# A hybrid diffusion backbone step: chunk 0's rows by one-hot products, and another close of the expert stage

## The chip, the cores and the metric

One core of a Trainium2 chip runs the whole kernel in one launch. The metric is device time in microseconds (us); the median of three runs is what a change is judged by. One further execution was profiled, and all rows below are from it.

## The reference

Two layers work on 384 tokens (128 of a prompt, 256 latent) of 1024 channels, all in fp32. In each layer a token mixer (pooling, differential attention, convolution) adds to x, a layer norm follows, and then a mixture of 32 experts: a router picks one of four groups for each token and two of that group's eight experts.

```python
g_logits = t @ router_grp + router_grp_b
g_w, g_idx = lax.top_k(softmax(g_logits), 1)
e_sel = (t @ router_exp + router_exp_b), of the chosen group
top_v, top_i = lax.top_k(e_sel, 2)
w = g_w * softmax(top_v)
h = silu(t @ w_gate[e]) * (t @ w_up[e])
y = sum over the two experts of w * (h @ w_down[e])
x = layer_norm(ALPHA * x + gate2 * y)
```

Only the two chosen experts count for a token, so the kernel gathers each expert's tokens.

## The kernel before

A *chunk* is up to 64 tokens of one expert, with that expert's weights (gate, up, down, 1 MB each). Chunks 0 to 30 are experts 0 to 30 in a fixed order; a loop of at least two turns in the middle (after chunk 19) takes expert 31 and whatever an expert has beyond 64 tokens. The engines run side by side, each through its own list in program order, and wait for each other by counted semaphores (`signal(...)`, `wait(sig, l, n)`).

**SP** (block.sync) issues the weights. `load_chunk(i)` (L615) waits until the slot is free and issues gate (L605), up (L607) and down (L612). There are six slots; chunks 0 to 4 are loaded ahead while the mixer still runs. Chunk 5 goes into a slot that overlaps the u tiles: its gate and up wait (L629 to L632) for the last turn of the u rows, for the three stores of the u rows and for chunk 0's rows; its down waits for the late places to be turned. Chunk 6 and later wait for the product that used the slot last. At a layer's end SP waits for the y loads (L671) and issues the next layer's modulation weights (L554), then its projection weights (L543).

**GpSimd** stores the u rows to DRAM (L735), and when the row indices are there it fetches each chunk's rows by indirect DMA (L743, four buffers), puts each chunk's y rows (L748), loads the y pairs at the end (L810), and then the next layer's lambda (L704).

**PE** does the router (L1146: for each of 8 k and 3 token tiles a product with the u tile as the weights and 36 router columns moving, and three for the bias), turns the u rows (L1164), counts ranks (L1170, L1172) and sums the codes from which VectorE makes the row indices (L1178), turns the late places (L1236), and then goes from chunk to chunk: turn the rows (L1196), gate and up (L1188, two halves in column pairs), turn h (L1259), down (L1203, two halves in column pairs).

**The late chunks.** Chunks 29 and 30 (PUT = 29) are not put to DRAM. `down_stacked` (L1208) lays each into 64 rows of two banks, ScalarE copies them to `ystack` (L1526), and `late_products` (L1305) puts them into token order by products with the one-hot `late_place`; L1316 adds the y pairs. VectorE has multiplied and added those (L2003, L2004).

**The norm** (`layer_norm(1)`): VectorE makes z tile by tile (L1793), PE sums each of the eight tiles by a product with ones (L1100), VectorE centres (L1808), ScalarE squares (L1476), PE sums again (L1110), and so on to the next layer's first projection (L923). In the gaps PE does the next layer's modulation products (L844).

**ScalarE** makes six of the eight u tiles (L1352), copies the u rows (L1501), the late places (L1517) and each chunk's y (L1533), and does the silu (L1508). **VectorE** does the routing (L1857 to L1902), the weights and late places (L1911 to L1929), the loop's tables (L1931 to L1936), and the copies between (L1941, L1946, L1950).

## Time and profile before

| what | value |
|---|---|
| median of 3 runs | 1070.59 us (1068.01 to 1070.65) |
| profiled execution, own time | 1068.11 us |
| its span, first to last instruction | 1066.3 us |
| mean granted TensorE clock | 0.958 |
| PE busy | 927.1 us (87%) |
| PE's weight loads busy | 562.7 us (53%) |
| VectorE, ScalarE, GpSimd busy | 370.2, 241.6, 178.1 us |
| HBM | 324 GB/s over the span |

The engines are PE (TensorE's products), PEld (its weight loads), DVE (VectorE), ACT (ScalarE), POOL (GpSimd) and SP; a "q" behind a name is the engine's sequencer. A line number is that of the kernel before. In fp32 each product in the source is two MATMUL instructions, a transpose one. In a timeline row stand the start (us), the time (us), engine, line, operation, tiles, partitions x elements and the count; in brackets the idle time ahead of it and what ended that.

### The profile page before, as it was taken

Reading aid. Unit: us, or ns where it says so; the run is one execution under the profiler, and the core shown is the slowest. Engines: PE = TensorE matmul, PEld = TensorE weight load, DVE = VectorE, ACT = ScalarE, POOL = GpSimd, SP = SyncE. Lnnn points to the kernel's source line nnn. Section 1 sums busy time; section 2 is a strip of 40 time slices with the busy share of each in tenths; the row PEclk is TensorE's granted clock in tenths of the full one; section 3 lists DMA queues with packets and bytes.
Section 4 is the critical chain, followed back from the end, with each engine's and each line's share of the span. In section 5 each row is a group of like instructions: output and inputs, shape, how many; then the busy total and the mean of one; then the engine's idle time right before and its main releaser. Section 6 shows DMA issues by size and latency. Waiting matters only on the chain.

```text
span 1066.3 us, 15005 instructions
## 1 busy us (share of the span) xinstructions
PE 927.1 (87%) x5778; PEld 562.7 (53%) x5778; DVE 370.2 (35%) x907; ACT 241.6 (23%) x578; POOL 178.1 (17%) x214
## 2 busy tenths in 40 slices
PE   5999999995889988878999998999598888887786
PEld 4655455563555554443555645556455555454344
DVE  0188551254111111113427855224521111121135
ACT  2210365051111111111230035604311111111104
POOL 3200000003333322221020000000323333322100
PEclk9999999986999999999999998998599999999997
DMA  9993271398999999996995306219799999899951
GB/s 317 379 380 130 78 296 42 115 370 305 412 413 414 411 413 412 410 411 246 407 373 192 119 26 269 121 39 371 309 400 412 414 412 412 331 415 411 413 218 60
DMA packets 80901, 321.95 MB, mean 302 GB/s; under 512 B 13358, under 2 KB 25990, under 8 KB 57536
## 3 DMA queue, kind: packets, MB, share of 16 engines
q1 hardware_dynamic: 66016, 295.72, 70.1%
q0 software_dynamic: 14816, 25.29, 6.6%
q8 instruction: 46, 0.75, 0.3%
q14 instruction: 23, 0.19, 0.0%
HBM read 321.46 MB, written 23.59 MB: 324 GB/s over the span
## 4 chain that ended last, share of the span: by engine, by line
PE 64%; SPq 18%; DMA 8%; ACT 5%; DVE 3%; issue 2%; POOLq 0%; ACTq 0%; DVEq 0%
PE ps L1188 13%; PE ps L923 11%; PE ps L1137 8%; SPq L605 6%; PE ps L1203 6%; SPq L612 6%; SPq L607 6%; DMA ring<-in_w_up 4%; PE ps L926 4%; PE ps L888 3%; PE ps L844 3%; DMA u_rows<-room 2%; PE ps L1146 2%; PE ps L1196 1%; ACT room L1476 1%
## 5 line engine op out<-in xcount | busy, mean ns | idle before, releaser
L1188 PE MATMUL ps<-ring,tail 128*64 128x256 f32 x1536 | 181.7, 388 | 14.8 <-DMA ring<-in_w_up 10.0
L1188 PEld LDWEIGHTS ps<-ring,tail 128*64 128x64 f32 x1536 | 125.8, 140 | 81.3 <-issue 25.6
L1946 DVE TENSOR_TENSOR room<-room,ps 128x128 f32<-128x128 f32 x68 | 19.5, 287 | 367.9 <-ACT room L1508 367.9
L923 PE MATMUL ps<-room,ring 128*128 128x384 f32 x352 | 118.1, 492 | 2.0 <-ACT room L1352 2.0
L748 POOL DMA_INDIRECT y_pairs<-tail,row_idx x58 | 58.3, 1004 | 285.7 <-ACT tail L1533 285.7
L923 PEld LDWEIGHTS ps<-room,ring 128*128 128x128 f32 x352 | 67.3, 192 | 46.1 <-issue 3.4
L1203 PE MATMUL ps<-ring,krow 128*64 128x512 f32 x352 | 85.2, 601 | 2.9 <-issue 1.6
L1188 PE MATMUL ps<-room,tail 128*64 128x256 f32 x640 | 73.1, 380 | 5.2 <-DMA room<-in_w_up 5.2
L1533 ACT ACTIVATE tail<-ps 128x512 f32<-128x512 f32 x58 | 34.6, 597 | 181.1 <-PE ps L1203 181.1
L743 POOL DMA_INDIRECT room<-u_rows,row_idx x66 | 68.0, 1030 | 42.6 <-issue 41.3
L1508 ACT ACTIVATE room<-ps 128x128 f32<-128x128 f32 x68 | 18.9, 278 | 226.4 <-PE ps L1188 226.4
L1188 PEld LDWEIGHTS ps<-room,tail 128*64 128x64 f32 x640 | 52.6, 137 | 31.1 <-DMA room<-in_w_up 8.7
L1661 DVE SCALAR_TENSOR_TENSOR room<-room,dw 128x414 f32<-128x414 f32 x118 | 67.7, 645 | 0.0
L1137 PE MATMUL ps<-room,ring 128*128 128x384 f32 x192 | 62.6, 486 | 0.0
L1941 DVE COPY tail<-ps 128x512 f32<-128x512 f32 x72 | 49.6, 691 | 26.0 <-PE ps L1196 18.0
L1259 PE MATMUL ps<-cst,room 128*128 128x128 f32 x62 | 20.4, 328 | 41.8 <-DVE room L1946 41.6
L1196 PE MATMUL ps<-cst,room 128*128 128x128 f32 x288 | 44.4, 279 | 8.6 <-DMA room<-u_rows,row_idx 6.5
L1137 PEld LDWEIGHTS ps<-room,ring 128*128 128x128 f32 x192 | 36.3, 190 | 24.9
L735 POOL DMA_DIRECT2D u_rows<-room x6 | 3.2, 535 | 253.6 <-ACT room L1501 253.6
L1259 PEld LDWEIGHTS ps<-cst,room 128*128 128x128 f32 x62 | 8.6, 139 | 69.5 <-DVE room L1946 69.5
L1203 PEld LDWEIGHTS ps<-ring,krow 128*64 128x64 f32 x352 | 25.1, 136 | 34.2 <-issue 34.2
L926 PE MATMUL ps<-ring,room 128*128 128x512 f32 x96 | 42.4, 594 | 0.0
(284 smaller groups left out, 1106.4 us busy)
## 6 DMA issues: line engine op xcount, KB each, us to landing
ring<-in_w_gate SPq DMA_DIRECT2D x48, 1024.0 KB, 16.9
ring<-in_w_up SPq DMA_DIRECT2D x48, 1024.0 KB, 23.4
ring<-in_w_down SPq DMA_DIRECT2D x48, 1024.0 KB, 24.0
ring<-in_w_mod SPq DMA_DIRECT2D x10, 3072.0 KB, 11.4
room<-in_w_gate SPq DMA_DIRECT2D x20, 1024.0 KB, 16.1
room<-in_w_up SPq DMA_DIRECT2D x20, 1024.0 KB, 21.0
room<-in_w_down SPq DMA_DIRECT2D x20, 1024.0 KB, 22.3
ring<-in_w_in SPq DMA_DIRECT2D x8, 1536.0 KB, 17.4
```

The source lines that it names most:

```text
L605: sp.dma_start(gate_w[s], g["w_gate"][l:l + 1, e].rearrange("o a (p k) f -> p (o a k) f", k=KD)).then_inc(sig.sem, 16)
L607: sp.dma_start(up_w[s], g["w_up"][l:l + 1, e].rearrange("o a (p k) f -> p (o a k) f", k=KD)).then_inc(sig.sem, 16)
L612: sp.dma_start(down_w[s], g["w_down"][l:l + 1, e].rearrange("o a (k p) n -> p (o a k) n", p=P)).then_inc(sig.sem, 16)
L743: pool.indirect_dma_start(rows, None, u_rows, bass.IndirectOffsetOnAxis(ap=idx, axis=0), bounds_check=2 * T - 1, oob_is_err=False).then_in ...
L748: pool.indirect_dma_start(y_pairs, bass.IndirectOffsetOnAxis(ap=idx, axis=0), rows, None, bounds_check=4 * T - 1, oob_is_err=False).then_i ...
L923: last = mm(ps[:, bank, 0:T], slot[s][:, k, c:c + P], uT[:, k, :], start=(k == 0), stop=(k == KD - 1))
L926: last = mm(ps[:, bank, 0:AW], uT[:, k, rows * P:(rows + 1) * P], slot[s][:, k, c:c + AW], start=(k == 0), stop=(k == KD - 1))
L1137: last = mm(ps[:, m % 4, 0:T], wt, mixT[:, k, :], start=(k == 0), stop=(k == KD - 1))
L1188: last = mm(ps[W * half:W * (half + 1), b, 0:2 * P].rearrange("p (j f) -> p j f", j=2), xc[:, b, k, :], gate_up_w[s][:, :, k, half * P:(ha ...
L1196: last = tr(ps[:, 5 + b, c * P:(c + 1) * P], rows[:, c * P:(c + 1) * P], ident)
L1203: last = mm(ps[W * half:W * (half + 1), 3 + b, :], hT[:, b, f * W:(f + 1) * W], down_w[s][:, f, half * 512:(half + 1) * 512], start=(f == ...
L1661: conv_own.append(own.add(v.scalar_tensor_tensor(cacc[:, c, :], src, wt, cacc[:, c, :], ALU.mult, ALU.add)))
```

## The change

The router's products are turned round: the router's 36 columns are the weights and 384 tokens move, so that eight products give the logits transposed; ScalarE adds the bias while copying, and three transposes bring them back. Chunk 0's rows are no longer fetched: VectorE makes a one-hot of chunk 0's places (two more steps ahead of the codes), and PE multiplies it with the u rows in SBUF, after eight filler products whose result nobody reads; ScalarE copies the rows to a y buffer, from which PE turns them. GpSimd's first fetch is chunk 1's. SP loads chunk 5's gate and up as soon as the u rows are turned, and ScalarE waits for the u stores ahead of chunk 0's silu. The loop's tables are made after chunk 0's copy. At the close the last chunk's gate and up weights come in two halves of four k each; chunks 29 and 30 use the plain `down`; the late places are made for both halves of the rows, and the late products go by chunk and by 64-row halves, three of them ahead of the wait for the last copy; GpSimd adds z tiles 0 to 3, and PE's ones-products take tiles 4, 5, 6, that sum, and 7.

```diff
@@ sync
-                def load_gate_up(s, e, sig):
+                def load_gate_up(s, e, sig, ks=slice(0, KD)):
...
                     elif i == 5:
-                        wait(urow_turned, l, 6)
-                        wait(u_stored, l, NT)
-                        wait(xg_loaded[XBUF_OF[0]], l, 1, alone=True)
+                        wait(urow_turned, l, 6, alone=True)
...
-                    load_gate_up(s, slice(i, i + 1), gate_up_loaded[s])
+                    if i < NS - 1:
+                        load_gate_up(s, slice(i, i + 1), gate_up_loaded[s])
+                    else:
+                        load_gate_up(s, slice(i, i + 1), gate_up_loaded[s], slice(0, h2))
+                        load_gate_up(s, slice(i, i + 1), last_half_loaded, slice(h2, KD))
@@ gpsimd
-                for i in range(XBUFS):
+                for i in range(1, XBUFS):
                     fetch_chunk(i)
...
+                for m in range(1, 4):
+                    wait(z_ready, l, KD + m + 1)
+                    if m > 1:
+                        wait(z2_sums, l, m - 1)
+                    nc.gpsimd.tensor_tensor(ln_t[:, 0, :], xT[:, 0, :] if m == 1 else ln_t[:, 0, :], xT[:, m, :],
+                                            ALU.add).then_inc(z2_sums.sem, 1)
@@ tensor
-                        for m in range(KD):
-                            wait(z_ready, l, KD + m + 1)
-                            last = mm(ps[:, 0, 0:T], C["ones"], xT[:, m, :], start=(m == 0), stop=(m == KD - 1))
+                        for m in (4, 5, 6, 0, 7):
+                            if m:
+                                wait(z_ready, l, KD + m + 1)
+                            else:
+                                wait(z2_sums, l, 3)
+                            last = mm(ps[:, 0, 0:T], C["ones"], xT[:, m, :] if m else ln_t[:, 0, :], start=(m == 4), stop=(m == KD - 1))
...
-                for k in (*range(U_ACT - 1), *range(U_ACT, KD), U_ACT - 1):
-                    u_tile(1, k)
-                    for t in range(NT):
-                        last = logits(t, uT[:, k, t * P:(t + 1) * P], router_w[:, k, :], False, k == U_ACT - 1)
+                for k in range(KD):
+                    u_tile(1, k)
+                    last = mm(ps[0:NG + NE, 6, 0:T], router_w[:, k, :], uT[:, k, :], start=(k == 0), stop=(k == KD - 1))
+                last.then_inc(logits_T.sem, 1)
+                wait(logits_copied, l, 1, alone=True)
+                for t in range(NT):
+                    last = tr(ps[:, 5, t * (NG + NE):(t + 1) * (NG + NE)], lgT[:, t * P:(t + 1) * P],
+                              ident[0:NG + NE, 0:NG + NE])
...
+                for n in range(FILL):
+                    mm(ps[:, 4, 0:T], C["ones"], xT[:, 0, :], start=True, stop=True)
                 wait(routed, l, 2)
+                wait(urow_ready, l, 6)
+                for t in range(NT):
+                    for half in range(2):
+                        last = mm(ps[W * half:W * (half + 1), 6, :], first_hot[:, t, :], urow[:, t, half * 512:(half + 1) * 512],
+                                  start=(t == 0), stop=(t == NT - 1), tile_position=(0, W * half))
+                last.then_inc(counted.sem, 1)
+                wait(routed, l, 3)
...
+                        if last_chunk and k == KD // 2:
+                            wait(last_half_loaded, l, 1)
...
+                def first_x():
+                    wait(logits_copied, l, 2)
+                    turn_x(0, yrow[:, 1, :], x_turned)
...
-                    for t in range(NT):
-                        last = tr(ps[:, 3, t * P:(t + 1) * P], late_rows[:, t, :], ident)
+                    for c in range(2):
+                        for t in range(NT):
+                            for half in range(2):
+                                last = mm(ps[W * half:W * (half + 1), 3 + c, t * P:(t + 1) * P],
+                                          late_rows[:, t, c * W:(c + 1) * W], ident, start=True, stop=True,
+                                          tile_position=(0, W * half), skip_group_check=True)
...
-                        wait(y_rows, l, i if i >= PUT else i - 1)
+                        wait(y_rows, l, i - 1)
-                        if i >= PUT:
-                            down_stacked(b, i - PUT, s, down_done)
-                        else:
-                            down(b, s, down_done)
+                        down(b, s, down_done)
...
-                def late_products(m):
-                    mm(ps[:, m, 0:T], ystack[:, m * P:(m + 1) * P], late_place, start=True, stop=False,
-                       skip_group_check=True)
+                def late_products(c, m):
+                    for half in range(2):
+                        r = slice(W * half, W * (half + 1))
+                        mm(ps[:, m + 4 * half, 0:T], ystack[r, c, m * P:(m + 1) * P], late_place[r, c, :],
+                           start=(c == 0), stop=False, tile_position=(W * half, 0), skip_group_check=True)
+                wait(y_rows, l, PUT + 1)
+                for m in range(3):
+                    late_products(0, m)
                 wait(y_rows, l, NS)
-                for m in range(KD):
-                    late_products(m)
+                late_products(0, 3)
+                for m in range(4):
+                    late_products(1, m)
@@ scalar
+                wait(logits_T, l, 1)
+                fn(lgT, ps[0:NG + NE, 6, 0:T], ID, bias=router_b[:]).then_inc(logits_copied.sem, 1)
...
+                wait(counted, l, 2)
+                fn(yrow[:, 1, :], ps[:, 6, :], ID).then_inc(logits_copied.sem, 1)
...
-                fn(late_place, ps[:, 3, 0:T], ID).then_inc(late_ready.sem, 1)
+                fn(late_place, ps[:, 3:5, 0:T], ID).then_inc(late_ready.sem, 1)
...
+                    if not first:
+                        wait(u_stored, l, NT)
                     main_silu(first)
...
                         if i >= PUT:
-                            r_ = slice(W * (i - PUT), W * (i - PUT + 1))
-                            fn(ystack[r_, :].rearrange("q (h n) -> q h n", h=2), ps[r_, 3:5, :], ID).then_inc(y_rows.sem, 1)
+                            fn(ystack[:, i - PUT, :], ps[:, 3 + i % 2, :], ID).then_inc(y_rows.sem, 1)
@@ vector
+                step(v.tensor_tensor(first_wide, hot[:, :, 0:W], bl(own_chunk[:, :, 0:1].rearrange("p i c -> p (i c)"), SIX, W), ALU.mult))
+                v.tensor_tensor(first_hot, first_wide[:, 0:NT], first_wide[:, NT:], ALU.add).then_inc(routed.sem, 1)
                 own.add(v.tensor_tensor(codes[:, :, 0:CHUNKS], own_chunk, bl(C["tok"], SIX, CHUNKS), ALU.mult))
...
+                v.tensor_tensor(late_rows, late_wide[:, 0:NT], late_wide[:, NT:], ALU.add).then_inc(late_hot.sem, 1)
-                wait(counted, l, 2)
+                wait(counted, l, 3)
```

## Rows read from the trace of the kernel before

**Rows 1.** The page's slices: DMA share in 40 equal slices, in tenths.

```profile
DMA  9993271398999999996995306219799999899951
```

**Rows 2.** Chain of waits in order of time: start us, us, what.

```profile
241.77 10.53 DMA u_rows<-room
253.30 2.85 DMA room<-u_rows,row_idx
258.13 5.88 PE ps L1188 x32
265.61 1.94 PE ps L1203 x8
267.55 3.47 PE ps L1188 x32
...
332.63 3.14 SPq L605
```

**Rows 3.** Timeline of the head of layer 0's expert stage.

```profile
224.56 5.37 ACT L1352 ACTIVATE room<-xT,modT 128x128 f32<-128x128 f32 x12 [2.17 <-DVE xT L1820]
...
226.28 8.48 PE L1146 MATMUL ps<-router_w,room 128*128 128x36 f32 x48
...
247.17 2.87 PE L1178 MATMUL ps<-room 128*128 128x94 f32 x12 [5.88 <-DVE room L1902]
...
251.31 0.55 DVE L1929 TENSOR_TENSOR room<-room 128x384 f32<-128x384 f32 x1
...
256.19 1.11 PE L1196 MATMUL ps<-cst,room 128*128 128x128 f32 x4 [3.32 <-DMA room<-u_rows,row_idx]
256.29 0.33 SPq L605 DMA_DIRECT2D room<-in_w_gate  x1
...
264.07 0.33 SPq L605 DMA_DIRECT2D ring<-in_w_gate  x1
```

**Rows 4.** Windows: stretch, us, five engines' busy us, granted clock, DMA share, GB/s.

```profile
228.00:229.00 1.00, 1.00 (x9) 1.00 (x9) 1.00 (x5) 1.00 (x4) 0.00 (x0) 0.74 0.95 389
...
242.00:243.00 1.00, 0.00 (x0) 0.00 (x0) 0.92 (x5) 0.85 (x3) 0.30 (x1) 0.57 0.97 360
...
262.00:263.00 1.00, 1.00 (x10) 0.72 (x8) 0.00 (x0) 0.00 (x0) 0.70 (x2) 0.69 1.06 414
```

**Rows 5.** Timeline of the close of layer 1's expert stage.

```profile
1026.42 3.62 PE L1212 MATMUL ps<-ring,krow 128*64 128x512 f32 x8 [0.43 <-issue]
...
1031.15 5.43 PE L1307 MATMUL ps<-room 128*128 128x384 f32 x16 [1.11 <-ACT room L1526]
1031.22 0.75 DVE L2003 TENSOR_SCALAR room<-room,r 128x1024 f32<-128x1024 f32 x1 [0.37 <-DMA room<-y_pairs]
1032.01 1.28 DVE L2004 SCALAR_TENSOR_TENSOR room<-room,r 128x1024 f32<-128x1024 f32 x1
...
1036.41 5.52 PE L1316 MATMUL ps<-cst,room 128*128 128x128 f32 x48
1037.38 5.40 DVE L1793 SCALAR_TENSOR_TENSOR xT<-ps,modT,xT 128x128 f32<-128x128 f32 x16 [4.09 <-PE ps L1316]
...
1041.77 5.33 PE L1100 MATMUL ps<-xT,cst 128*128 128x384 f32 x16
```

**Rows 6.** DMA issues within 996.3 to 996.6, layer 1's chunk 30: median us to landing.

```profile
ring<-in_w_up SPq DMA_DIRECT2D x1, 1024.0 KB, 24.4
```

**Rows 7.** The modulation weights' tile, 480 to 560: issues, and us to landing.

```profile
L554 SPq DMA_DIRECT2D ring<-in_w_mod x3: 378/440/441, 504.1 to 505.1; - x3
...
DMA to landing us min/median/max: 11.3/18.2/22.7
```

**Rows 8.** Timeline between the layers.

```profile
527.97 4.50 PE L844 MATMUL ps<-ring,sT 128*32 128x512 f32 x40
...
535.87 9.57 PE L923 MATMUL ps<-room,ring 128*128 128x384 f32 x24 [2.02 <-ACT room L1352]
```

More of the change, by code:

```diff
@@ L93 @@
 U_ACT, U_DVE = 6, 2
+FILL = 8
 PP = 8
@@ L422, in build @@
         u_stored = signal("u_rows_stored", NT, 16)
-        xg_loaded = [signal(f"chunk_x_rows{b}", XBUF_OF.count(b), 16) for b in range(XBUFS)]
+        xg_loaded = [signal(f"chunk_x_rows{b}", XBUF_OF[1:].count(b), 16) for b in range(XBUFS)]
         x_turned = signal("chunk_x_turned", NS, credit=XBUFS)
@@ L1143, in _ @@
                 wait(rt_loaded, l, 4)
-                def logits(t, lhs, rhs, first, end):
-                    return mm(ps[:, 6, t * (NG + NE):(t + 1) * (NG + NE)], lhs, rhs, start=first, stop=end,
-                              skip_group_check=True)
-                for t in range(NT):
-                    logits(t, C["ones"][0:1, :], router_b[:], t == 0, False)
-                for k in (*range(U_ACT - 1), *range(U_ACT, KD), U_ACT - 1):
-                    u_tile(1, k)
-                    for t in range(NT):
-                        last = logits(t, uT[:, k, t * P:(t + 1) * P], router_w[:, k, :], False, k == U_ACT - 1)
+                for k in range(KD):
[3 more added lines that the diff above has]
+                wait(logits_copied, l, 1, alone=True)
+                for t in range(NT):
+                    last = tr(ps[:, 5, t * (NG + NE):(t + 1) * (NG + NE)], lgT[:, t * P:(t + 1) * P],
+                              ident[0:NG + NE, 0:NG + NE])
                 last.then_inc(logits_ready.sem, 1)
@@ L1179, in _, with gate_up @@
                 last.then_inc(counted.sem, 1)
-                wait(urow_ready, l, 6)
-                wait(idx_ready, l, 1)
-                def gate_up(b, s, sig):
+                def gate_up(b, s, sig, last_chunk=False):
                     for k in range(KD):
+                        if last_chunk and k == KD // 2:
+                            wait(last_half_loaded, l, 1)
                         for half in range(2):
@@ L1206, in down @@
                     last.then_inc(sig.sem, 1)
-                def down_stacked(b, c, s, sig):
-                    for f in range(2):
-                        for half in range(2):
-                            last = mm(ps[W * c:W * (c + 1), 3 + half, :], hT[:, b, f * W:(f + 1) * W],
-                                      down_w[s][:, f, half * 512:(half + 1) * 512],
-                                      start=(f == 0), stop=(f == 1), tile_position=(0, W * c))
-                    last.then_inc(sig.sem, 1)
                 def main_x(i):
@@ L1245, in main_chunks @@
                 def main_chunks(first, end):
-                    if first == 0:
-                        late_places()
-                    main_x(first)
-                    if first:
-                        main_x(first + 1)
-                    main_gate_up(first)
-                    if not first:
+                    if first:
+                        main_x(first)
+                        main_x(first + 1)
+                        main_gate_up(first)
+                    else:
+                        late_places()
+                        first_x()
+                        main_gate_up(first)
                         main_x(first + 1)
@@ L1928, in _ @@
                 v.tensor_scalar(row_idx[:], code_big, C["row"], None, ALU.add).then_inc(idx_ready.sem, 1)
-                v.tensor_tensor(late_rows, late_wide[:, 0:NT], late_wide[:, NT:], ALU.add).then_inc(late_hot.sem, 1)
-                own.add(v.tensor_scalar(extra_tab[:, 0:1], C["chunk"][0:1, 0:1], float(NS), None, ALU.add))
-                own.add(v.tensor_scalar(extra_tab[:, 1:LISTED + 1], extras_f[:], -1.0, None, ALU.add))
-                twos = over[0:1, 0, :]
-                step(v.tensor_scalar(twos, C["chunk"][0:1, 2:2 * S64 + 1:2], nextra, None, ALU.is_le))
-                step(v.tensor_reduce(over[0:1, 1, 0:1], twos, AX, ALU.add))
-                v.tensor_scalar(turns_tab[:, l:l + 1], over[0:1, 1, 0:1], 2.0, 2.0, ALU.mult, ALU.add).then_inc(chunks_ready.sem, 1)
                 def copy_x(b, sig):
@@ L1956, in main_x, with loop_tables @@
                     copy_x(i % 2, xc_ready)
+                def loop_tables():
+                    own.add(v.tensor_scalar(extra_tab[:, 0:1], C["chunk"][0:1, 0:1], float(NS), None, ALU.add))
+                    own.add(v.tensor_scalar(extra_tab[:, 1:LISTED + 1], extras_f[:], -1.0, None, ALU.add))
+                    twos = over[0:1, 0, :]
+                    step(v.tensor_scalar(twos, C["chunk"][0:1, 2:2 * S64 + 1:2], nextra, None, ALU.is_le))
+                    step(v.tensor_reduce(over[0:1, 1, 0:1], twos, AX, ALU.add))
+                    v.tensor_scalar(turns_tab[:, l:l + 1], over[0:1, 1, 0:1], 2.0, 2.0, ALU.mult, ALU.add).then_inc(chunks_ready.sem, 1)
                 def main_hidden(i):
```

50 lines of the change are left out of this document (29 added, 21 removed).

## The prediction

> **What bounds the kernel now.** I read the page's forty slices first, for the DMA share [rows 1], then the chain of waits in order of time [rows 2], then the timeline, windows and landings at the head and the close of the expert stage [rows 3 to 8]. In rows 1 the reader is to see the DMA engines at nine tenths or more through both expert stages (slices 10 to 17 and 29 to 37), with a hole ahead of each (8 and 7 where the experts begin). Rows 2 tell the rest: behind the hole the chain runs over the stores of the u rows (10.53 us), the indirect fetch of chunk 0's rows (2.85) and the first gate/up product. Up to 332.6 the chain steps through PE at 6.84 us a chunk, (332.63 - 3.47 - 267.55) / 9, of which gate/up is 3.47 and down 1.94; from then on it is SP's queue, whose issues take 2 to 3 us because the rings are full. So in layer 0 the weights' stream sets the end, and it can begin in earnest only when chunk 0's gate/up has given slot 3 back: SP issues chunk 6 at 264.07 [rows 3], right behind that product. Whatever brings this product forward moves the whole stage.
>
> At the head the clock matters as much as the order. Rows 4: the granted clock falls to 0.50 (1.2 GHz) within 228 to 229, in the router's 36-column products, and falls again within 242 to 243, after PE went idle; it comes back to 1.00 (2.4 GHz) only within 262 to 263, some 4.5 us into gate/up of chunk 0. That is why this product takes 5.88 us and the later ones 3.47 [rows 2].
>
> At the close [rows 5] chunk 30's down product takes 3.62 us where a plain one takes 1.94 [rows 2], since its two halves share columns of the array; PE then idles 1.11 for ScalarE's copy, does the late products (5.43), the transposing sums (5.52) and the eight ones-products of the norm (5.33), one behind the other.
>
> **The head, part by part** (layer 0's times). *Router.* 48 instructions of 8.48 us [rows 3] become 16 of 128x384, priced by the late products' shape, 5.43 for 16 [rows 5], 0.34 each. ScalarE delivers the last of its u tiles at 229.93 [rows 3]; the three steps still due then take 2.0, to 232.0. A ScalarE copy (0.5, estimate between this shape's neighbours) and three transposes (0.28 each at most, from four in 1.11 [rows 3]) follow, so VectorE starts at 233.2 instead of 234.8, when the 48 ended. I keep 0.9 of these 1.6 us at the rank counts, since the rank products, short and after an idle stretch, may now run at 1.2 GHz. ScalarE's copies of the u rows and the stores start some 2 us sooner.
>
> *First rows.* VectorE gets two more steps ahead of the codes: 384 elements, 0.55 [rows 3], and 192, 0.35 at most; PE began the code sums at 247.17 after 5.88 idle [rows 3], so the rank counts ended at 241.3; with 0.9 off, first_hot, which now comes ahead of the two code steps, is ready at about 246.4. Queued behind the two steps are the codes, 0.9 later than they could be. PE meanwhile runs 16 filler instructions from 240.4: 5.4 us at 2.4 GHz, 10.8 at 1.2. I take 6.6, to 247.0: they begin slow, and dense products brought the clock up before [rows 4]. Then twelve instructions in column pairs, as the down product (eight in 1.94 [rows 2]): 2.9, to 249.9. ScalarE's copy hides behind the code sums: 2.87 at 1.2 GHz [rows 3], 2.0 taken at 2.4, to 251.9. The late places become 24 small instructions where there were three; each between 0.07 and 0.11 (the gate/up stream is 3.47 for 32), 2.2 taken, to 254.1. Four transposes (1.11 at 1.2 GHz [rows 3]) and VectorE's copy, 1.5 together: gate/up of chunk 0 starts at 255.6 instead of 258.13 and takes 3.7, to 259.3 instead of 264.0. That is 4.7; I take 4.0, for the clock may still be low in some of it. Ends: 1.5 (all of it slow, fillers short) and 5.6 (all fast).
>
> *DMA order.* SP no longer waits for the u stores and chunk 0's rows before chunk 5's gate and up weights: they are issued before 240 instead of at 256.29 [rows 3], as the turns of the u rows are done before the last store's issue at 241.77 [rows 2], and 2 MB leave the hole's far side. They are queued ahead of nothing SP has; but the three u stores and the fetch of chunk 1 share the engines with them. At some 400 GB/s [rows 4] 2 MB are 5.2 us, so the stores (landing at 252.3 [rows 2], issued 2 us sooner) land between 250.3 and 255.5; I take 251. The first fetch waits for the row indices (252.8, three short VectorE steps behind the code sums); at 2.85 us alone [rows 2], up to twice that in company, it lands at 257 to 259.5, just as PE asks for chunk 1. ScalarE's new wait for the u stores stands ahead of chunk 0's silu, due at 259.3, and so does its copy of the late places, now twice as wide: nothing. VectorE's loop tables move behind chunk 0's copy; their first reader is the loop, 20 chunks on. The router's bias loads keep their number. In layer 0, where the stream is the bound, chunk 6 now finds the engines empty, which adds about 1.1 to the 4.0: **5.1**. In layer 1 PE is the pacer up to the second turn of the loop, so the head is worth **4.0**.
>
> **The close.** *Down 29 and 30.* Each 3.62 becomes 1.94. The first brings gate/up 30 forward by 1.6, if its weights are there: up landed at 996.40 + 24.4 = 1020.8 [rows 6], and PE would be free 1.6 ahead of 1021.4 (down 30 at 1026.42 [rows 5], less 1.5 of turns and 3.5 of gate/up), at 1019.8. Split in halves, the first four steps start at once and the second half (1020.8) is there before they end. Without the split 1.0 of the 1.6 would be lost; that is its whole worth. Two more issues on SP cost nothing, as its queue is full anyway.
>
> *Late products.* 32 instructions with 64 rows instead of 16 with 128. No row here has a pair of 64-row tiles; bounds: each pair in one time, 5.4 in all, or one after the other, 10.9. The nearest row, column pairs at 1.94 for eight [rows 2], shows half-array pairs side by side; I take 5.6. Three of eight run before ScalarE's last copy. Down 30 runs from 1024.8 to 1026.8, so PE is through at 1032.4. But the sums wait for VectorE, which waits for the last y load: its last two steps, 0.75 from 1031.22, released by DMA, and 1.28 from 1032.01 [rows 5], end at 1033.3. So the transposing sums start at 1033.4 instead of 1036.41: 3.0. **What is late next is the y load**, and it is DMA's.
>
> *Norm sums.* PE does five tiles instead of eight: 3 x 0.67 = 2.0 less [rows 5]. GpSimd must have three adds done 7.5 us after the sums begin (5.5 and two us of tiles 4 to 6); VectorE's z steps begin 0.97 in and take 5.40 for eight tiles [rows 5], so it can start at 2.4, and up to 1.7 us each is hidden. VectorE's add of the shape takes 0.55 [rows 3]; I take 1.1, nearer to that row than to four times it, 2.2, which I let stand as the far end and which would cost 1.5. The Trainium skill advises against this edit (GPSIMD Engine Reference, Engine selection): elementwise work goes to VectorE, a two-input operation on GpSimd being about twice as slow. No run here shows one yet; by that rule an add is 1.1 us, and the cover still holds. Behind GpSimd's adds only the lambda loads of the next layer are queued, due only when that layer starts. Layer 1's close: 3.0 + 1.9 = **4.9**.
>
> *Between the layers* the same 4.9 can't all arrive. The next modulation weights are issued when the y loads land; the last part is issued at 505.1 and lands 22.7 later, at 527.8 [rows 7]. Before, PE began the last five steps at 527.97 [rows 8], so this wait was hidden by chance; now it shows. Steps 6 and 7 take 1.8 of the 4.50 [rows 8], so they end at 529.6 instead of 532.5, and the projection at 535.87 [rows 8] moves by 2.9 at most; **2.6** taken, for its own weights come right behind.
>
> **Sum.** 5.1 + 2.6 + 4.0 + 4.9 = 16.6. The profiled execution took 1068.1 us (span 1066.3), at the low end of the three runs; the median, 1070.59, is 2.5 higher. 1068.1 - 16.6 = 1051.5; for a median I add 1.0, as one run of the three stood at the low end too: **1052.5**. What a measurement can tell from no change is about 0.3%, 3.2 us.
>
> **Rivals.**
> 1. *The clock stays low longer* (0.18). Gate/up 0 at 5.88 again, or fillers ending late: each head is worth 2 less. For it: the small code sums and late places just ahead of it; the router's small products did lower the clock. Against: far fewer idle gaps. 16.6 - 4 = 12.6: 1056.5.
> 2. *Row halves take turns* (0.08). Late products last 10.9: sums start 1.3 later than before, the norm gives 1.9 back; each close is worth 0.6. 5.1 + 0.5 + 4.0 + 0.6 = 10.2: 1059.
> 3. *Chunk 0 is early but chunk 1 is not* (0.10): the change doesn't do what it says. The weights of chunk 5 hold the stores and the fetch back, PE waits for chunk 1's rows, heads are worth 2 and 0.5. For it: the last store took 10.53 us among the weights of earlier chunks [rows 2]. 10.0: 1059.
> 4. *Slower* (0.05). The clock stays at 1.2 GHz from the fillers to the end of gate/up 0: fillers 10.8 to 251.2, first rows 5.4, code sums 2.9, late places 4, turn and copy 1.8, product 5.88: 271, 7 later than 264.0. Two heads cost 13, the closes give 7.5: 1074.5. It decides if the clock does not rise within the fillers, 10 us of full-width products; 4.5 us of gate/up sufficed before [rows 2, 4].
>
> **Numbers.** Forecast 0.56 (1048 to 1056.5), the rivals as given, 0.03 for the rest. Range 1046.5 to 1060.5: it takes in the upper end of the heads, rivals 1 to 3, and leaves out the fourth. Faster 0.91, same 0.04, slower 0.05.
>
> **What would show it.** Right: granted clock 1.00 in gate/up 0, its end 4 to 5 us nearer to the router; chunk 6's issue right behind; no wait of PE for chunk 1's rows; down 30 at 1.94; late products hidden under the y sums; the first ones-products on tiles 4 to 6 and no wait for GpSimd; a new wait of PE for modulation weights between the layers. Wrong: fillers over 8 us, late products over 8, or GpSimd adds over 1.7 each.

## The result, and the profile after

The changed kernel takes 1055.82 us (median of 4 runs, 1055.03 to 1058.03) where the kernel before takes 1070.62 beside it: 14.8 us less, a ratio of 0.9861 (95% interval 0.9836 to 0.9886). In the last experiment the same code took 1055.92, 0.9879 (0.9858 to 0.9900). The forecast was 1052.5: inside its range, 3.3 us too low, about as much as a measurement can tell. But the gain does not come from where the forecast had it.

The profiled run took 1055.03 us, with a span of 1053.2, 13.1 less than before. A second profile of the same code, from the last experiment, has a span of 1051.9, 14.4 less; it shows what repeats. The *head* is the stretch from the router to gate/up of chunk 1, the *close* what follows gate/up 29, the *hold* what makes chunk 5's weights wait, and the *hole* the time in which the DMA engines then move next to nothing. How much earlier than before the two reach each place (us from the span's start; the forecast's sums beside them):

```
                                     before   after  earlier   second  earlier   forecast
layer 0: rank products begin          240.2   238.7    1.5      238.8    1.4       0.9
         gate/up 0 ends               264.0   257.8    6.2      257.8    6.2       4.0
         gate/up 1 begins             267.4   263.7    3.7      263.3    4.1
         gate/up 29 begins            486.3   480.4    5.9      480.0    6.3       5.1
layer 1: first projection begins      535.9   528.5    7.4      529.2    6.7       7.7
         gate/up 1 begins             778.8   768.9    9.9      769.3    9.5      11.7
         gate/up 29 begins           1012.7  1002.1   10.6     1003.3    9.4      11.7
         last instruction ends       1066.3  1053.2   13.1     1051.9   14.4      16.6
```

The page's slices of the changed kernel: the granted clock and the DMA share, in tenths.

```profile
PEclk9999999999999999999999999999999999999997
DMA  9993171199999999996995307209999999899961
```

Against [rows 1] there is a 9 now in slices 9 and 28 (counted from 0), where 8 and 7 stood: the hole ahead of either expert stage is closed. Closer up, the timeline of layer 0's head (start us, us, engine, line, tiles, idle time before and what ended it):

```profile
240.31 6.33 PE L1193 MATMUL ps<-xT,cst 128*128 128x384 f32 x16
...
249.29 1.58 PE L1204 MATMUL ps<-room 128*128 128x94 f32 x12
...
251.22 1.53 PE L1259 MATMUL ps<-cst,room 128*64 128x128 f32 x24 [0.35 <-DVE room L1961]
...
252.92 1.12 POOL L753 DMA_INDIRECT room<-u_rows,row_idx  x1 [12.49 <-DVE row_idx L1966]
...
254.17 3.67 PE L1213 MATMUL ps<-ring,tail 128*64 128x256 f32 x32 [0.83 <-issue]
...
257.92 0.33 SPq L613 DMA_DIRECT2D ring<-in_w_gate  x1
...
260.24 0.66 PE L1221 MATMUL ps<-cst,room 128*128 128x128 f32 x4 [2.39 <-DMA room<-u_rows,row_idx]
...
263.66 3.65 PE L1213 MATMUL ps<-room,tail 128*64 128x256 f32 x32
```

Gate/up of chunk 0 runs at full clock, 3.67 against 5.88 [rows 2], and SP's issue of chunk 6 stands right behind it, 6.15 earlier than in [rows 3]. What is new is the wait of 2.39 us at 260.24: chunk 0 is done, and chunk 1's rows are not there. In layer 1 the same wait is 2.65, and the clock falls behind it: the turn takes 1.07 instead of 0.66, down 0 2.61 instead of 1.94.

The close of layer 1, which answers to [rows 5]:

```profile
1014.08 1.94 PE L1228 MATMUL ps<-ring,krow 128*64 128x512 f32 x8 [0.43 <-issue]
...
1015.95 5.43 PE L1332 MATMUL ps<-room 64*128 64x384 f32 x32
...
1021.18 0.75 DVE L2043 TENSOR_SCALAR room<-room,r 128x1024 f32<-128x1024 f32 x1 [1.64 <-DMA room<-y_pairs]
...
1023.31 7.25 PE L1345 MATMUL ps<-cst,room 128*128 128x128 f32 x48 [1.93 <-DVE room L2044]
...
1026.72 0.99 POOL L825 TENSOR_TENSOR room<-xT 128x384 f32<-128x384 f32 x1 [15.27 <-DVE xT L1828]
...
1032.98 0.81 PE L1119 MATMUL ps<-xT,cst 128*128 128x384 f32 x2
```

Down 30 and the late products are as forecast (1.94; 5.43 for 32 instructions of 64 rows), and PE is through at 1021.4. Then it idles 1.93 us for the last y tile, and the sums take 7.25 where they took 5.52. The windows say why (the third number from the end is the granted clock, then DMA share, GB/s):

```profile
1022.00:1023.00 1.00, 0.00 (x0) 0.00 (x0) 1.00 (x1) 0.00 (x0) 0.00 (x0) 1.00 0.00 0
1023.00:1024.00 1.00, 0.69 (x5) 0.69 (x6) 0.26 (x1) 0.00 (x0) 0.00 (x0) 0.92 0.00 0
1024.00:1025.00 1.00, 1.00 (x7) 1.00 (x6) 0.36 (x2) 0.00 (x0) 0.00 (x0) 0.50 0.00 0
```

Behind the idle stretch the clock is at 0.50, 1.2 GHz, for some three us. The second profile has the same code without this:

```profile
1021.59 0.75 DVE L2043 TENSOR_SCALAR room<-room,r 128x1024 f32<-128x1024 f32 x1 [0.38 <-DMA room<-y_pairs]
1023.72 5.62 PE L1345 MATMUL ps<-cst,room 128*128 128x128 f32 x48 [1.17 <-DVE room L2044]
```

There the third y tile came 1.3 us sooner behind the second, PE idled 1.17, and the sums took 5.62. So the close gave 2.5 us in the first profile (13.1 - 10.6) and 5.0 in the second (14.4 - 9.4); of the difference 1.6 is the clock in the sums (7.25 against 5.62) and 0.8 the longer wait for the y tile.

Between the layers, answering to [rows 8], PE waits for weights twice in a row:

```profile
523.01 1.92 PE L860 MATMUL ps<-ring,sT 128*32 128x512 f32 x16 [2.94 <-DMA ring<-in_w_mod]
...
528.46 16.79 PE L939 MATMUL ps<-room,ring 128*128 128x384 f32 x46 [2.15 <-DMA ring<-in_w_in]
```

### The profile page after: what moved, and what is told of

Same layout as the page of the kernel before. It is cut to its first block, busy times and chain, and to the rows that moved or that the text cites. A ratio compares the mean times of both kernels' runs of the same rounds, so it can differ in the third digit from the quotient of the medians.

```text
span 1053.2 us, 15119 instructions
## 1 busy us (share of the span) xinstructions
PE 923.0 (88%) x5826; PEld 549.1 (52%) x5826; DVE 372.4 (35%) x911; ACT 242.6 (23%) x582; POOL 182.1 (17%) x218
## 4 chain that ended last, share of the span: by engine, by line
PE 59%; SPq 18%; DMA 11%; DVE 5%; ACT 4%; issue 2%; POOL 0%; POOLq 0%; DVEq 0%; ACTq 0%
PE ps L939 11%; PE ps L1213 11%; PE ps L1156 8%; PE ps L1228 6%; SPq L613 6%; SPq L615 6%; SPq L620 5%; DMA ring<-in_w_up 5%; PE ps L942 4%; PE ps L904 3%; DMA ring<-in_w_in 3%; PE ps L860 2%; DMA room<-y_pairs 2%; PE ps L1221 1%; DMA room<-u_rows,row_idx 1%
## 5 line engine op out<-in xcount | busy, mean ns | idle before, releaser
L1213 PE MATMUL ps<-ring,tail 128*64 128x256 f32 x1536 | 175.7, 380 | 14.2 <-DMA ring<-in_w_up 9.5
L1228 PE MATMUL ps<-ring,krow 128*64 128x512 f32 x384 | 93.7, 605 | 4.8 <-issue 3.5
L1285 PE MATMUL ps<-cst,room 128*128 128x128 f32 x62 | 20.4, 329 | 41.5 <-DVE room L1975 41.5
L1228 PEld LDWEIGHTS ps<-ring,krow 128*64 128x64 f32 x384 | 27.5, 137 | 39.4 <-issue 39.4
## 6 DMA issues: line engine op xcount, KB each, us to landing
ring<-in_w_mod SPq DMA_DIRECT2D x10, 3072.0 KB, 11.4
```

Source lines behind the costliest of these rows:

```text
L1213: last = mm(ps[W * half:W * (half + 1), b, 0:2 * P].rearrange("p (j f) -> p j f", j=2), xc[:, b, k, :], gate_up_w[s][:, :, k, half * P:(ha ...
L1228: last = mm(ps[W * half:W * (half + 1), 3 + b, :], hT[:, b, f * W:(f + 1) * W], down_w[s][:, f, half * 512:(half + 1) * 512], start=(f == ...
```

## The experiments

Runs that share the code ahead of a place still differ there: the rank products of layer 0 begin between 238.3 and 241.0. Below, stages are therefore compared by their length.

**Which half of the head gives the gain.** Two kernels take the head apart. The first is the changed kernel with the old hold on chunk 5's weights:

```diff
                     elif i == 5:
-                        wait(urow_turned, l, 6, alone=True)
+                        wait(urow_turned, l, 6)
+                        wait(u_stored, l, NT)
+                        wait(xg_loaded[XBUF_OF[1]], l, 1, alone=True)
```

> The changed kernel, with chunk 5's gate and up weights held back on SP until the u rows are stored and chunk 1's rows are there, as before they waited for chunk 0's. Theory: it is these 2 MB, queued ahead of it, that make chunk 1's fetch take 7.3 us where the first fetch took 2.85 before, and so make PE wait 2.4 and 2.65 us. Then the fetch lands some 3 us behind its issue, PE's wait for chunk 1's rows is gone, and gate/up of chunk 1 begins 1 us earlier in layer 0 and 2 earlier in layer 1 (no fall of the clock to 1.2 GHz there). But in layer 0, where the stream of weights sets the end, the engines stand empty for 3 to 4 us again and the stage ends that much later. Sum +1 to +4 on the changed kernel's 1055.8: 1057 to 1060. Rival 1: PE's order alone counts and the weights have slack: 3 us faster, 1053. Rival 2: the fetch is slow for a reason of its own: it still takes 7, the hole lasts until 260, and both stages end 4 or more later: 1064.

The second is the kernel before, with its hold taken away:

```diff
                     elif i == 5:
-                        wait(urow_turned, l, 6)
-                        wait(u_stored, l, NT)
-                        wait(xg_loaded[XBUF_OF[0]], l, 1, alone=True)
+                        wait(urow_turned, l, 6, alone=True)
```

> The kernel before, with one edit: chunk 5's gate and up weights no longer wait for the u stores and chunk 0's rows. Theory: this fills the hole of the stream, but chunk 0's fetch then takes some 7 us instead of 2.85, so gate/up of chunk 0 ends some 4 later; in layer 0 the two about cancel (-1 to 0), in layer 1, paced by PE, the 4 stay: 3 slower than before, 1073 to 1075. Without chunk 0's rows made on PE the weights could not go first. Rival: the early weights alone bring layer 0's gain and the fetch does not suffer: 1064 to 1066.

Measured: 1064.66 (0.9951, 0.9933 to 0.9969) and 1073.14 (1.0016, 1.0004 to 1.0029). Of the held one the view of the DMA queues, first the GB/s of 40 slices of 6 us from 240 to 480, then chunk 1's fetch by itself with its time to landing:

```profile
GB/s 403 366 66 362 414 406 420 417 413 408 417 410 418 416 412 410 418 415 407 413 414 415 414 410 410 413 409 408 417 412 417 411 410 412 408 408 406 418 401 384
...
room<-u_rows,row_idx POOLq DMA_INDIRECT x1, 3.9
```

The same of the kernel before with the hold taken away (its fetch is chunk 0's):

```profile
GB/s 381 425 416 116 65 417 367 395 412 419 414 408 412 420 413 410 421 416 408 414 402 415 415 413 413 411 413 410 408 418 407 415 415 409 412 402 419 410 411 409
...
room<-u_rows,row_idx POOLq DMA_INDIRECT x1, 6.4
```

And of the changed kernel:

```profile
GB/s 406 419 415 386 337 381 424 417 408 417 412 413 415 415 411 413 417 416 409 410 412 416 412 408 411 413 413 406 416 413 414 410 412 410 404 407 419 404 389 335
...
room<-u_rows,row_idx POOLq DMA_INDIRECT x1, 7.3
```

And of the kernel before:

```profile
GB/s 386 344 79 378 388 411 416 419 412 415 412 413 409 421 409 416 412 419 406 408 411 415 417 412 409 416 406 407 417 414 415 412 410 411 414 399 413 413 408 414
```

This is the study's main reading. The kernel before and the held one have the same hole (79 and 66 GB/s in the third slice), and both end it with chunk 5's weights, issued at 256.29 [rows 3] and 257.08: before moves 378 GB/s from 258 on, ahead of chunk 6's issue at 264.07. With the hold, chunk 6 is issued at 258.46 and chunk 1 begins at 262.4, 5.6 and 4.9 earlier than before; yet gate/up 29 begins at 486.0 against 486.3, and in layer 1 at 1012.4 against 1012.7. PE's whole earliness is worth 0.3 to 0.4 us to the stages as long as the engines stand all but empty from about 251 to 258. Without the hold but with chunk 0 fetched, the hole only moves: chunk 5's bytes have run out by 260, chunk 6 is issued at 267.62, behind a fetch of 6.4 us and a slow gate/up 0, and gate/up 29 is 2.8 later than before. Only both together close the hole: chunk 5's weights bridge it up to 258, and chunk 0, whose rows need no fetch, lets chunk 6 go at 257.92. Then layer 0's stage gives 5.9. Of the first expectation the short fetch (3.9), the end of PE's wait and the earlier chunk 1 came; its price did not: the hold costs 8.8 us, not 1 to 4. In the profiles 5.6 of that lie in layer 0's stage and some 3 in layer 1, where a gain was expected (from the projection to gate/up 29 477.0 us, as before, 476.9, where the two profiles of the changed kernel have 473.7 and 474.1). Rival 2 named 1064, but by a fetch of 7, which did not come. The second expectation held in the total (1073 to 1075); in layer 0 it was 2.8 and not 0. The profiles of that kernel and of the one before lie 6.2 apart, the medians 2.9, so the profiles may overstate its loss.

**Does it matter how many bytes lie ahead of the fetch.** Gate early, up behind:

```diff
+                    if i == 5:
+                        sp.dma_start(gate_w[s], g["w_gate"][l:l + 1, i:i + 1].rearrange(
+                            "o a (p k) f -> p (o a k) f", k=KD)).then_inc(gate_up_loaded[s].sem, 16)
+                        wait(late_turned, l, 1, alone=True)
+                        sp.dma_start(up_w[s], g["w_up"][l:l + 1, i:i + 1].rearrange(
+                            "o a (p k) f -> p (o a k) f", k=KD)).then_inc(gate_up_loaded[s].sem, 16)
```

> The changed kernel, with chunk 5's gate weights as early as in it, but its up weights held until the late places are turned (252.8 in the changed kernel), just ahead of chunk 1's fetch. Theory: the fetch is slow by the bytes that lie ahead of it; with 1 MB less it lands in 5 us instead of 7.3, chunk 1 begins 1 to 2 us sooner in each layer, and no hole opens, as the rest is issued before the engines are empty: 1 to 3 faster, 1053 to 1055. Rival: the fetch is slow by sharing the engines with anything at all; it still takes 6 to 7, and nothing changes: 1055 to 1056.

1060.74 (0.9917, 0.9901 to 0.9932): 4.8 us slower than the changed kernel on the same chip. From its timeline:

```profile
254.10 0.33 SPq L648 DMA_DIRECT2D room<-in_w_up  x1
254.44 1.12 POOL L759 DMA_INDIRECT room<-u_rows,row_idx  x1 [12.36 <-DVE row_idx L1972]
254.52 0.39 SPq L620 DMA_DIRECT2D room<-in_w_down  x1
...
262.35 1.11 PE L1227 MATMUL ps<-cst,room 128*128 128x128 f32 x4 [3.24 <-DMA room<-u_rows,row_idx]
```

The fetch took 7.9 us, not 5, and PE waited 3.24. But the edit does not test its theory: the up weights went out 0.34 us ahead of the fetch and the down weights right behind, so both megabytes were on their way with it. In the changed kernel up was issued at 237.02 and had landed by 257.0, and only down went out next to the fetch (252.84). A kernel whose weights go out behind the fetch, with no hole, was not run. The measured fetches line up by what runs beside them: 2.8 and 3.9 with the engines empty, 5.5 to 8.0 with weights on their way. How much of this goes by the number of bytes stays open. The rival missed too, as it had no loss at all; of the 4.8 us, gate/up 1 begins some 1.5 later in each layer (26.4 and 27.2 us behind the rank products, in the two profiles of the changed kernel 24.5 to 26.0), and the rest stays open.

**The fillers of the head.**

```diff
-FILL = 8
+FILL = 0
```

> The changed kernel without its 16 filler instructions. Theory: they hold the clock. Without them the granted clock stays at 0.50 from the rank products on: the first rows take 5.6 us instead of 2.8, the code sums 2.9 instead of 1.6, the late places and the turn 2 more, gate/up of chunk 0 5.9 or more instead of 3.67; the row indices come 4 us later, and gate/up of chunk 1 begins 3 to 5 us later in each layer: 1062 to 1065. Rival: since PE waits for chunk 1's rows anyway, and these come sooner when the weights ahead of them have drained, most of the loss is covered: 1056 to 1058.

1055.75 (0.9868, 0.9850 to 0.9887): no difference. Two rows of layer 1 show both sides:

```profile
750.32 4.82 PE L1198 MATMUL ps<-room,tail 128*64 128x512 f32 x12 [6.01 <-DVE tail L1937]
...
764.83 0.66 PE L1221 MATMUL ps<-cst,room 128*128 128x128 f32 x4 [1.62 <-DMA room<-u_rows,row_idx]
```

The first rows do begin at 1.2 GHz and take 4.82 instead of 2.80, but their own work brings the clock up: the code sums take 1.58, as with fillers. The fetch goes out 1.5 later and lands in 6.3 instead of 7.3, and gate/up 1 begins 25.0 us behind the rank products, against 26.0 and 25.8. In layer 0 this is 26.2 against 25.0 and 24.5, and the stage is 1.9 later; at the next layer's projection 0.4 of that is left, for between the layers the weights' landing decides. The rival came closer, and even it expected some loss.

**Fillers where PE idles now.** Twelve instructions ahead of chunk 1's turn, sixteen ahead of the sums:

```diff
+                        wait(late_ready, l, 1)
+                        for n in range(6):
+                            mm(ps[:, 4, 0:T], C["ones"], xT[:, 0, :], start=True, stop=True)
                         main_x(first + 1)
...
+                for n in range(8):
+                    mm(ps[:, 0, T:512], C["ones"], xT[:, 0, 0:P], start=True, stop=True, skip_group_check=True)
                 wait(y_sum, l, NT)
```

> The changed kernel with 12 filler instructions of 384 columns more between gate/up of chunk 0 and chunk 1's turn (2.0 us at 2.4 GHz, in a wait of 2.4 and 2.65), and 16 of 128 columns between the late products and the transposing sums (1.8 us, in a wait of 1.5 and 1.9). Theory: in layer 1 PE's idle stretches at 761.7 and 1021.4 are followed by a granted clock of 0.50, which costs 1.1 us up to gate/up of chunk 1 and 1.7 us in the sums (7.25 instead of 5.52). With PE busy the clock stays at 1.00 and both come back; in layer 0 the clock held, and nothing changes: 2.8 faster, 1053. Rival: the clock falls there for another reason, the sums keep 7 us, and the fillers only stand in the way by 0.2 to 0.5 each: 1056 to 1057.

1056.11 (0.9874): no gain. I had mis-sized the first set, as its rows in layer 1 show:

```profile
762.10 4.14 PE L1282 MATMUL ps<-xT,cst 128*128 128x384 f32 x12
...
766.08 0.60 PE L1221 MATMUL ps<-cst,room 128*128 128x128 f32 x4
```

Twelve take 4.14 us, not 2.0, and PE came to chunk 1's rows 1.8 late (they landed 6.8 us behind their issue at 757.45). The clock did hold: the turn took 0.60, down 0 1.94, the sums 5.52. So it was run again with `range(3)`:

> The changed kernel with fillers in both of PE's idle stretches as in the run that filled the holes, but with 6 instructions ahead of chunk 1's turn, not 12: at 2.4 GHz one of 384 columns takes 0.34 us, so that 12 took 4.1 and overran the rows by 1.5; 6 take 2.0 in a wait of 2.4 and 2.65. Theory: the clock stays at 1.00 in both holes of layer 1; 1.1 us come back up to gate/up of chunk 1, 1.7 in the sums (5.52 again): 1053. Rival: the clock holds, but what it gives back at the head is waited for elsewhere, and only the close's 1.7 shows: 1054. If neither shows in the total, 1055.8, other waits take both.

1055.98 (0.9866): the stages gave what was expected (layer 1's gate/up 1 24.3 us behind the rank products; 30.5 us from gate/up 29 to the squares of the norm, where the first profile of the changed kernel has 32.3 and the second 29.9), the total did not: layer 0's stage was 244.1 us from the rank products to gate/up 29, against 241.7 and 241.2. In single runs a us or two is lost in this spread.

**The close, undone as a whole** (last weights whole, the last two down products stacked, eight full late products, norm sums on PE):

```diff
-                        down(b, s, down_done)
+                        if i >= PUT:
+                            down_stacked(b, i - PUT, s, down_done)
+                        else:
+                            down(b, s, down_done)
...
-                wait(y_rows, l, PUT + 1)
-                for m in range(3):
-                    late_products(0, m)
                 wait(y_rows, l, NS)
-                late_products(0, 3)
-                for m in range(4):
-                    late_products(1, m)
+                for m in range(KD):
+                    late_products(m)
```

> The changed kernel with its close undone: last weights unsplit, the last two down products stacked in one column half, eight full late products behind both, all norm sums on PE; the head as changed. Theory, from the two traces: layer 0's stage keeps its 5.9 us, layer 1's head its 2.8; lost are the close of layer 1 (2.5) and what came with it between the layers (1.5): 1060. Rival 1: the close is worth what the forecast had, 4.9 and 2.6: 1063. Rival 2: it is worth nothing, as the y loads set the end: 1056.

1059.84 (0.9909, 0.9894 to 0.9924), as the theory had it: the close and what follows it between the layers are worth about 4 of the 14.8 (by the ratios to the kernel before, 3 to 5).

**Its parts: GpSimd's adds**

```diff
-                        for m in (4, 5, 6, 0, 7):
...
+                        for m in range(KD):
+                            wait(z_ready, l, KD + m + 1)
+                            last = mm(ps[:, 0, 0:T], C["ones"], xT[:, m, :], start=(m == 0), stop=(m == KD - 1))
```

with GpSimd's loop of three adds taken out.

> The changed kernel with GpSimd's three adds undone: PE sums all eight tiles of z by ones-products again. Theory: the adds (0.99 to 1.07 us each) lie under the z steps, and the three products that they replace come back in full at layer 1's close: 16 instructions, 5.3 us, where ten took 3.5 with their gaps, so 1.9 slower at the end of the run. Between the layers nothing, since PE waits 2.9 us for modulation weights behind it. 1057.7. Rival: PE waited for GpSimd or the z steps anyway, and undoing costs under 0.5: 1056.

```profile
1023.15 5.62 PE L1335 MATMUL ps<-cst,room 128*128 128x128 f32 x48 [0.69 <-DVE room L2034]
...
1028.61 5.33 PE L1109 MATMUL ps<-xT,cst 128*128 128x384 f32 x16
```

In the stage the theory holds: 11.4 us from the sums to the squares, against 9.5 in the second profile of the changed kernel, with the clock high in both. In the total, 1054.63 (0.9859, 0.9844 to 0.9874), the 1.9 does not appear; it is of the size of the interval, and in this run PE waited 0.69 us for the third y tile where the first profile of the changed kernel has 1.93. Why the total shows nothing is open.

**And the split of the last weights**

```diff
-                    if i < NS - 1:
-                        load_gate_up(s, slice(i, i + 1), gate_up_loaded[s])
-                    else:
-                        load_gate_up(s, slice(i, i + 1), gate_up_loaded[s], slice(0, h2))
-                        load_gate_up(s, slice(i, i + 1), last_half_loaded, slice(h2, KD))
+                    load_gate_up(s, slice(i, i + 1), gate_up_loaded[s])
```

> The changed kernel with the last chunk's gate and up weights loaded whole. Theory (the forecast's): without the split gate/up of chunk 30 waits 1 us for its weights in layer 1, and this is half hidden under the y loads: 0 to 0.5 slower. From the trace of the changed kernel it is less: the last half is there before PE asks, gate/up 30 follows down 29 without a wait in both layers, as whole weights would then do too if they land within the 3.7 us of gate/up 29 and 3 more: 0. Rival: the weights land behind 1008.98 in layer 1, and the whole wait shows: 1 to 2 slower.

```profile
1012.72 3.67 PE L1206 MATMUL ps<-ring,tail 128*64 128x256 f32 x32 [0.75 <-DMA ring<-in_w_up]
```

1056.31 (0.9875, 0.9856 to 0.9894). Gate/up 30 does wait, 0.75, and begins 7.8 us behind gate/up 29 instead of 6.9; but the sums begin 20.5 behind it, as in the second profile (20.4), since they wait for the y loads. The split is worth nothing that shows here.

**A version that beats both.** Between the layers SP issues the modulation weights only when all three y tiles have landed. In the changed kernel the engines are empty by then:

```profile
497.00:498.00 1.00, 1.00 (x10) 0.62 (x8) 0.45 (x1) 0.00 (x0) 0.00 (x0) 1.00 0.08 16
498.00:499.00 1.00, 1.00 (x10) 0.62 (x8) 0.00 (x0) 0.00 (x0) 0.00 (x0) 1.00 0.02 8
499.00:500.00 1.00, 0.66 (x6) 0.05 (x2) 0.95 (x2) 0.00 (x0) 0.00 (x0) 1.00 0.00 0
```

```diff
-                    for t in range(NT):
+                    for t in range(NT - 1):
                         wait(y_loaded[t], l, 1)
```

> The changed kernel, where SP issues the next layer's first modulation weights when two of the three y loads have landed, not all three. Theory: between the layers the stream sets the time: the DMA engines stand empty from 497.1 to 500.2, and PE then waits 2.94 us for modulation weights and 2.15 for the projection's. Issued some 3.7 earlier, the weights land 2 to 3.5 earlier; the third y tile lands 1 to 2 later, which PE's wait covers; layer 1 begins 1.5 to 3 earlier: 1053 to 1054.5. Rival: the third y tile, sharing the engines with 3 MB, lands 3 or more later, the sums and the norm come later by as much, and layer 1 begins no earlier: 1056 to 1058.

1053.14 (0.9839, 0.9825 to 0.9852). The projection begins 44.8 us behind layer 0's gate/up 29, against 48.1 and 49.2; the wait for modulation weights is gone, the third y tile came no later. With the fillers in both holes as well:

> The changed kernel with the early modulation weights, and with fillers in both of PE's idle stretches (6 instructions of 384 columns, 16 of 128). Theory: the terms add, since they lie in different stages: 2 to 3 between the layers, 1.7 in layer 1's close where the clock would have fallen, up to 1 where chunk 1 is waited for: 1051 to 1052.5. Rival: what the fillers give back is within the spread from run to run, and only the early weights show: 1053 to 1054.

1050.80 (1049.80 to 1051.23), 0.9818 (0.9806 to 0.9831): 5.1 us under the changed kernel on the same chip, just under what was expected. That is more than the two edits showed alone (2.7 and nothing); why is not shown. Its rows in layer 1's head:

```profile
760.58 2.20 PE L1282 MATMUL ps<-xT,cst 128*128 128x384 f32 x6
762.62 0.65 PE L1221 MATMUL ps<-cst,room 128*128 128x128 f32 x4
...
764.30 1.94 PE L1228 MATMUL ps<-ring,krow 128*64 128x512 f32 x8
```

Gate/up 1 begins 24.2 us behind the rank products, the projection 45.0 behind gate/up 29, the squares 30.5 behind it. The changed kernel ran unchanged beside it:

> The changed kernel, unchanged, beside the next ones. In five kernels with the same head the time from the rank products of layer 0 to gate/up of chunk 1 was 25.0 to 27.1 us, and the third y tile came 0.4 or 1.6 behind the second: the same is expected here, and 1055 to 1056.5 in all. If a second profile shows no idle stretch of 1.9 us ahead of layer 1's sums, or no fall of the clock behind one, the 1.7 us that I put down to it are not the rule.

1055.92; what it showed stands in the first section (its 24.5 us to gate/up 1 lies just under the 25.0 expected). It corrected one reading: the fall of the clock at the close comes in some runs, not in all. It is there in two of the eight profiles that have this close without fillers.

## Why the prediction was right or wrong

**Head of layer 0, 5.1 forecast, 5.9 and 6.3 measured: right in size, wrong in its split.** The forecast gave 4.0 to PE's earliness and 1.1 to the engines found empty, by the sentence "Whatever brings this product forward moves the whole stage". The two halves of the head show 0.3 for the one alone and 2.8 lost for the other alone; the 5.9 belongs to their meeting, and that 5.1 came close is luck. The step that failed is the reading that the stream "can begin in earnest only when chunk 0's gate/up has given slot 3 back": in the trace of before it moves 378 GB/s from 258 on, six us ahead of chunk 6's issue, and the held kernel issues chunk 6 5.6 earlier for 0.3. The product's end matters only through the issue behind it, and only if the bytes up to that issue are bridged. The steps on the way held: router done at 232.09 (232.0 forecast), VectorE from 233.24 (233.2), fillers 6.33 (6.6), the u stores landed at 251.2 (251), code sums 1.58 (2.0), late places 1.53 (2.2); gate/up 0 ended at 257.84 where 259.3 was worked out.

**"In layer 1 PE is the pacer" failed by the same run.** The held kernel's PE reaches layer 1's gate/up 1 238.2 us behind the projection, before's 243.0; gate/up 29 comes at 477.0 and 476.9. There too the hole has to close before PE's earliness counts.

**The fetch of chunk 1 was the other step that failed.** It was priced at 2.85 us alone and "up to twice that in company": it took 7.27 and landed at 260.19, behind the whole range of 257 to 259.5. Rival 3 named this and priced it wrongly: chunk 1 was late by 2.4, yet layer 0's stage gave more than forecast. Layer 1 lost by it: its head, 4.0 forecast, gave 2.5 and 2.8 (from the projection to gate/up 1), where the last kernel, with fillers in that wait, gave 4.5. The rows for it were at hand: fetches among weights landed in up to 7.6 us in the trace of before, too.

**Between the layers, 2.6 forecast, 1.5 and 0.4 measured.** The new wait came as forecast, for the modulation weights. Their last part was read at 523.01, 42.6 us behind gate/up 29, where the forecast kept before's 41.5 (527.8 [rows 7] less 486.3); the y tiles came 1 us later, and the weights are issued behind them. In the second profile PE also took 3.59 instead of 1.92 for the steps behind the wait, at 1.2 GHz. The kernel with the head alone has 49.5 us here, as before.

**Close of layer 1, 4.9 forecast, 5.0 where the clock held, 2.5 where it fell.** Late products, down products, the start of the sums (21.2 and 20.4 us behind gate/up 29, from 23.7: 2.5 and 3.3, with 3.0 forecast) and GpSimd's adds (0.99 to 1.07) are as worked out. What was left out is the idle stretch itself: "What is late next is the y load" was seen, that PE idling there may cost the clock of the sums, 1.7, was not. The Trainium skill (GPSIMD Engine Reference, Engine selection) counts a two-input operation on GpSimd as about twice as slow as on VectorE; the traces agree, with 0.99 to 1.07 against 0.55 [rows 3], and its advice to keep such work on VectorE does not decide here, since PE is what is freed.

Rival 1 did not come in the head: the clock was back at 1.00 within the fillers. Nor did rival 2, with 32 row-half instructions in 5.43, or rival 4. But the forecast's reason for the fillers was wrong: the run without them is no slower.

## What to carry to other kernels

Where a stream of transfers sets a stage's end, look for the hole in it and ask which two things close it: the bytes that bridge it and the event that releases the next; each alone may be worth nothing, or less. A transfer priced on empty engines must be priced again once something is moved in beside it. And where an engine has been made early, see what it then waits for: the idle time itself can cost the clock of what follows.

## What was not expected of the hardware

A row fetch took 2.8 to 3.9 us with the engines empty and 5.5 to 8.0 beside weights, 7.9 with 2 MB issued right around it. The granted clock fell behind idle stretches of PE of 1.93 (1021.4) and 2.65 us (761.7), and behind one of 2.59 between the layers in the second profile, though not behind 2.94 at the same place in the first. The length of the stretch alone does not decide: ahead of layer 1's sums the clock fell behind 1.88 (no fillers) and held behind 1.91 (up held) and 1.86 (early modulation weights); ahead of chunk 1's turn in layer 0 it held behind 2.39 (changed kernel) and fell behind 2.40 (norm sums on PE). At 1.2 GHz 48 sums of 128 columns took 7.25 instead of 5.52. Twelve dense products that began at 1.2 GHz brought the clock up by themselves, in 4.82 us. Pairs of 64-row products ran side by side: 32 in 5.43 us, as long as 16 of 128 rows [rows 5].
